# Moving the refills' up matrices of a MoE layer to ScalarE's DMA queue

## The chip, the cores and the metric

The kernel runs on one core of one Trainium2 chip. The metric is the device time of one execution in microseconds, lower is better; the number given for a kernel is the median of its runs.

## What is computed

One layer of a streaming encoder: a token mixer, a LayerNorm, a mixture of experts and a second LayerNorm, for 512 tokens of 1024 float32 values. Only the mixture of experts is touched. Each token is sent to 2 of 32 experts (4 groups of 8). An expert is a SwiGLU block with three matrices: gate and up of 1024 x 256, down of 256 x 1024, each 1 MB in float32.

```python
x = layer_norm(DEEPNORM_ALPHA * x + hybrid_mixer(x, ...))
for g in range(N_GROUPS):                       # 4 groups of 8 experts
    cw = combine * group_mask[..., g:g + 1]      # weights of the two chosen experts
    hid = silu(einsum('bsd,edf->bsef', x, w_gate[g])) * einsum('bsd,edf->bsef', x, w_up[g])
    y = y + einsum('bsef,efd->bsd', hid * cw[..., None], w_down[g])
x = layer_norm(DEEPNORM_ALPHA * x + y)
```

The kernel does not compute all experts for all tokens: it gives each expert 64 slots and gathers the tokens that chose it.

## The kernel before

Every engine has its own instruction stream, written out by hand, and semaphores order them. The mixer takes the first half of the time. Behind it the kernel routes the tokens, writes the rows of h to HBM, and runs a loop over the 32 experts, n = 0 to 31.

For expert n, GpSimd (POOL) gathers its 64 rows into `xe` (three buffers; `get`, line 498). TensorE turns them (`turn_x`, line 1317), VectorE scales and shifts them into `xeT`. `gate_up` (lines 1320 to 1331) multiplies them by both matrices in 8 steps each, lines 1328 and 1329, into the two halves of one PSUM bank; it waits for `s_gate_w[r]` and `s_up_w[r]`, the semaphores of the two loads into ring slot r, and counts `s_gu` when it is done. ScalarE (ACT) takes silu of the gate half (`silu`, line 698), VectorE multiplies by the up half, TensorE turns the product (line 1340), VectorE copies it, and `down` (line 1352) multiplies by the third matrix and counts `s_dn`. ACT copies out the first half of the result (`first_half_out`, line 705), VectorE the second (line 1022), and POOL scatters the rows to HBM (`put`, line 510).

TensorE's order in step n is: gate_up(n+1), turn_x(n+2), down(n), turn_hidden(n+1). ACT's is silu(n+1), then first_half_out(n).

The weights live in a ring of RING = 6 slots in SBUF, each with a gate, an up and a down matrix. Slots 0 to 5 are filled ahead of the loop. For experts 6 to 31 SyncE (SP) issues the refills (`refill`, lines 388 to 395), all on its one DMA queue: `one_before` (line 386) waits until the gate matrix of expert e-1 has landed, line 390 waits for `s_gu` of expert e-6, then gate and up are issued (lines 345, 348), line 394 waits for `s_dn` of expert e-6, and down is issued (line 351). 24 of the refills are in a register loop (`Fori`), the last two are unrolled. Once expert 29 is done SP also loads gain and shift of the second LayerNorm (lines 405, 406) into slot 5. When all puts have landed (`s_all`) SP reads the expert rows back and the second LayerNorm follows.

Of the kernel before, what the change touches and what calls it, by code (L numbers as in the profile page):

```python
# [29 lines left out]
ds = bass.ds  # L30


def build(nc, x, w_in, w_out, rel_bias, ln1_g, ln1_b, w_group, b_group, w_expert, b_expert,
# [14 lines left out]
    E = G * EG  # L48
# [5 lines left out]
    RING = 6  # L54
    EXPERT_ROUNDS = E // RING
# [20 lines left out]
    with ExitStack() as ctx:  # L76
# [17 lines left out]
        def sem(name):  # L94
            return ctx.enter_context(nc.semaphore(name))
# [98 lines left out]
        gate_w, up_w, down_w = [], [], []  # L194
# [63 lines left out]
        s_up_w = [sem(f"s_up_w{r}") for r in range(RING)]  # L258
# [18 lines left out]
        w_up_v = w_up.rearrange("l g e (p c) f -> p (l g e) (c f)", p=P)  # L277
# [26 lines left out]
        def _(sp):  # L304
# [36 lines left out]
            def expert_matrix(r, e, which):  # L341

                one = slice(e, e + 1) if isinstance(e, int) else ds(e, 1)
                if which == 0:
                    sp.dma_start(gate_w[r][:, :, :].rearrange("p c f -> p (c f)"),
                                 w_gate_v[:, one, :].rearrange("p e n -> p (e n)")).then_inc(s_gate_w[r], 16)
                elif which == 1:
                    sp.dma_start(up_w[r][:, :, :].rearrange("p c f -> p (c f)"),
                                 w_up_v[:, one, :].rearrange("p e n -> p (e n)")).then_inc(s_up_w[r], 16)
                else:  # L350
                    sp.dma_start(down_w[r][:, :, :],
                                 w_down_v[:, one, :, :].rearrange("p e b d -> p (e b) d")).then_inc(s_down_w[r], 16)
# [35 lines left out]
            def refill(r, e):  # L388
                sp.wait_ge(s_gu, e + (1 - RING))
                sp.nop(nofuse=True)  # L390
                expert_matrix(r, e, 0)
                expert_matrix(r, e, 1)
                sp.wait_ge(s_dn, e + (1 - RING))
                sp.nop(nofuse=True)
                expert_matrix(r, e, 2)

            with sp.Fori(1, EXPERT_ROUNDS) as rd:
                for r in range(RING):
                    one_before(r, rd)
                    refill(r, rd * RING + r)  # L400
            for e in range(RING * EXPERT_ROUNDS, E):
                one_before(e % RING, e // RING)
                refill(e % RING, e)
# [162 lines left out]
        def _(act):  # L566
# [126 lines left out]
            def silu(q, n):  # L693

                act.wait_ge(s_gu, n + 1)
                if not isinstance(n, int) or n >= 2:
                    act.wait_ge(s_prod, n - 1)
                nc.scalar.activation(silu_g[SLOTS:2 * SLOTS, q, :], GATE[q], ACT.Silu).then_inc(s_silu, 1)  # L698

            def first_half_out(q, n, put_uses):  # L700

                act.wait_ge(s_dn, n + 1)
                if not isinstance(n, int) or n >= 2:
                    act.wait_ge(s_put[q], 16 * put_uses)
                nc.scalar.activation(y_rows[0:SLOTS, q, 0:D // 2], DN[q][0], ACT.Copy).then_inc(s_ya, 1)  # L705

            def step(n, q, put_uses, more=True):

                if more:
                    silu(1 - q, n + 1)  # L710
                first_half_out(q, n, put_uses)

            silu(0, 0)
            for n in range(RING):
                step(n, n % 2, n // 2)
            with act.Fori(1, EXPERT_ROUNDS) as rd:
                for r in range(RING):
                    step(rd * RING + r, r % 2, rd * (RING // 2) + r // 2)
            for n in range(RING * EXPERT_ROUNDS, E):
                step(n, n % 2, n // 2, more=n + 1 < E)  # L720
            act.wait_ge(s_passes, 1)
            n_passes = act.value_load(passes_i[0:1, 0:1], min_val=0, max_val=S // SLOTS)
            with act.If(n_passes > 1):
                with act.Fori(1, n_passes) as ps:
                    with act.Fori(0, E) as e:
                        n = E * ps + e
# [685 lines left out]
```

## Time and profile before

| | us |
|---|---|
| median of 3 runs | 614.65 |
| lowest and highest | 612.13, 616.31 |
| profiled execution | 614.14 |
| its span, first to last instruction | 612.3 |

| stretch of the span | what runs |
|---|---|
| 0 to about 290 us | token mixer and its projections |
| 290 to 316 | first LayerNorm, routing, slots |
| 316 to 572 | the loop over the experts |
| 572 to 612.3 | last put, read-back, second LayerNorm, output |

PE is busy 507.1 us of the span, VectorE 271.2, POOL 190.5, ACT 159.1. The DMA engines moved 140.07 MB, of which the experts' matrices are 96 times 1 MiB. Busy times are sums over a whole stretch; whether an engine or the memory sets the pace has to be read where a wait ends last. The mean granted clock of TensorE was 0.927 of full speed.

### The profile page before, as it was taken

The page shows a single profiled execution, that of the slowest core. Times are in us where ns is not written, and L with a number is a line of the kernel's source. Part 1 is how long each engine was busy: PE and PEld are TensorE (multiplying, and loading weights), DVE is VectorE, ACT ScalarE, POOL GpSimd, SP SyncE. Part 2 cuts the span into 40 slices and gives each one's busy share as a digit, 9 for nine tenths or more (in the row PEclk, how much of TensorE's full clock was granted, in tenths as well). Part 3 has the DMA queues.
Part 4 walks back from the last instruction along what each step waited for, and adds up shares of the span by engine and source line. Part 5 has one row for each costly group of instructions (what it writes and reads, how often), then busy time and mean ns, then how long its engine had stood idle before and what let it go on. Part 6 is the DMA issues. An engine that isn't in the chain of part 4 may idle for free. (4 is left out here: it accounts for less than half of the span.)

```text
span 612.3 us, 8770 instructions
## 1 busy us (share of the span) xinstructions
PE 507.1 (83%) x3136; PEld 347.7 (57%) x3136; DVE 271.2 (44%) x453; ACT 159.1 (26%) x312; POOL 190.5 (31%) x213
## 2 busy tenths in 40 slices
PE   4999999999999977998559999999977968887200
PEld 4887776667666745886435556656554644554000
DVE  2301187778656645006522773333423223233187
ACT  4222345454544532225201111111111011011131
POOL 4443536545131310440141443332222221221123
PEclk9999999999999977999759999999989899899755
DMA  7433223312112132599917999999999999998352
GB/s 250 130 103 104 69 70 109 68 43 70 35 35 70 60 144 107 210 347 368 365 57 266 381 385 373 383 385 372 368 377 377 388 366 350 395 393 334 107 225 114
DMA packets 52606, 140.07 MB, mean 229 GB/s; under 512 B 11344, under 2 KB 27744, under 8 KB 44384
## 3 DMA queue, kind: packets, MB, share of 16 engines
q1 hardware_dynamic: 47120, 130.21, 57.8%
q0 software_dynamic: 5456, 9.47, 4.8%
q8 instruction: 18, 0.29, 0.2%
q14 instruction: 12, 0.10, 0.1%
HBM read 135.45 MB, written 12.60 MB: 242 GB/s over the span
## 5 line engine op out<-in xcount | busy, mean ns | idle before, releaser
L1328 PE MATMUL bank<-gate_w,xeT 128*64 128x256 f32 x512 | 125.8, 402 | 20.7 <-DMA up_w<-in_w_up 19.5
L1329 PE MATMUL bank<-up_w,xeT 128*64 128x256 f32 x512 | 126.5, 404 | 0.0
L462 POOL TENSOR_TENSOR w_lo<-raw,w_hi 128x1024 fp32r<-128x1024 f32 x32 | 80.6, 2517 | 130.7 <-ACT w_hi L575 130.7
L1328 PEld LDWEIGHTS bank<-gate_w,xeT 128*64 128x64 f32 x512 | 71.6, 145 | 49.8 <-issue 24.6
L990 DVE TENSOR_TENSOR xeT<-bank,gain_T 128x512 f32<-128x512 f32 x32 | 22.1, 691 | 147.4 <-PE bank L1317 147.4
L510 POOL DMA_INDIRECT expert_rows<-y_rows,idx_put x32 | 31.5, 986 | 162.6 <-DVE y_rows L1022 153.0
L1329 PEld LDWEIGHTS bank<-up_w,xeT 128*64 128x64 f32 x512 | 71.6, 145 | 0.0
L1352 PE MATMUL bank<-down_w,hidT 128*64 128x512 f32 x256 | 62.0, 604 | 0.9 <-issue 0.9
L1125 PE MATMUL bank<-xT_hi,w_hi 128*128 128x512 f32 x128 | 53.4, 417 | 0.8 <-ACT values L594 0.8
L698 ACT ACTIVATE silu_g<-bank 64x256 f32<-64x256 f32 x32 | 12.0, 375 | 157.6 <-PE bank L1329 157.6
L1127 PE MATMUL bank<-xT_lo,w_hi 128*128 128x512 f32 x128 | 50.5, 395 | 0.0
L1126 PE MATMUL bank<-xT_hi,w_lo 128*128 128x512 f32 x128 | 50.4, 393 | 0.0
L575 ACT ACTIVATE w_hi<-raw 128x1024 fp32r<-128x1024 f32 x32 | 33.9, 1058 | 62.0 <-PE bank L1127 47.6
L1317 PEld LDWEIGHTS bank<-ident,xe 64*128 64x128 f32 x256 | 30.6, 200 | 19.2 <-issue 19.2
L1317 PE MATMUL bank<-ident,xe 64*128 64x64 f32 x256 | 35.0, 279 | 7.3 <-DMA xe<-h_rows,idx_get 5.7
L705 ACT ACTIVATE y_rows<-bank 64x512 f32<-64x512 f32 x32 | 18.9, 591 | 80.6 <-PE bank L1352 80.6
L498 POOL DMA_INDIRECT xe<-h_rows,idx_get x32 | 31.2, 975 | 26.7 <-POOL idx_get L495 25.5
L778 DVE TENSOR_TENSOR_SCAN fail<-fail 128x512 f32<-128x512 f32 (+3 forms) x32 | 27.0, 882 | 24.0 <-POOL fail L473 23.8
L1125 PEld LDWEIGHTS bank<-xT_hi,w_hi 128*128 128x128 f32 x128 | 24.0, 188 | 17.8 <-issue 11.4
L615 ACT ACTIVATE wT<-bank 128x512 f32<-128x512 f32 (+3 forms) x64 | 24.3, 431 | 35.9 <-PE bank L1186 35.6
L1125 PE MATMUL bank<-w_hi,yT_hi 128*128 128x512 f32 x64 | 26.4, 412 | 4.3 <-POOL w_lo L462 4.3
L1199 PE MATMUL bank<-wT,values 128*64 128x128 f32 x320 | 25.5, 290 | 4.2 <-ACT wT L615 4.2
(153 smaller groups left out, 778.5 us busy)
## 6 DMA issues: line engine op xcount, KB each, us to landing
gate_w<-in_w_gate SPq DMA_DIRECT2D x32, 1024.0 KB, 8.6
up_w<-in_w_up SPq DMA_DIRECT2D x32, 1024.0 KB, 11.5
down_w<-in_w_down SPq DMA_DIRECT2D x32, 1024.0 KB, 13.9
raw<-in_w_in SPq DMA_DIRECT2D x24, 512.0 KB, 3.8
raw<-in_w_out SPq DMA_DIRECT2D x8, 512.0 KB, 3.4
hx<-in_x SPq DMA_DIRECT2D x4, 512.0 KB, 5.2
h_rows<-hx SPq DMA_DIRECT2D x4, 512.0 KB, 11.1
first_y<-expert_rows SPq DMA_DIRECT2D x4, 512.0 KB, 6.8
```

What stands on the lines that cost most here:

```text
L462: nc.gpsimd.tensor_tensor(w_lo[:, slot, :], raw[:, slot, :], w_hi[:, slot, :].bitcast(F32), ALU.subtract).then_inc(s_lo, 1)
L498: pool.indirect_dma_start(out=xe[:, a, :], out_offset=None, in_=h_dram, in_offset=bass.IndirectOffsetOnAxis(ap=idx_get[:, a:a + 1], axis=0 ...
L510: pool.indirect_dma_start(out=y_dram, out_offset=bass.IndirectOffsetOnAxis(ap=idx_put[:, q:q + 1], axis=0), in_=y_rows[0:SLOTS, q, :], in_ ...
L575: nc.scalar.activation(w_hi[:, slot, :], raw[:, slot, :], ACT.Copy).then_inc(s_hi, 1)
L778: ins = nc.vector.tensor_tensor_scan(f, f, f, 1.0, ALU.mult, ALU.min)
L1125: nc.tensor.matmul(dst, a_hi, b_hi, start=start, stop=False)
L1126: nc.tensor.matmul(dst, a_lo, b_hi, start=False, stop=False)
L1127: return nc.tensor.matmul(dst, a_hi, b_lo, start=False, stop=stop)
L1317: mm = nc.tensor.transpose(XE[:, c, :], xe[:, a, c::KD], ident[0:SLOTS, 0:SLOTS])
L1328: nc.tensor.matmul(GATE[q], xeT[:, q, c, :], gate_w[r][:, c, :], start=(c == 0), stop=(c == KD - 1))
L1329: mm = nc.tensor.matmul(UP[q], xeT[:, q, c, :], up_w[r][:, c, :], start=(c == 0), stop=(c == KD - 1))
L1352: mm = nc.tensor.matmul(DN[q][j], hidT[:, q, b, :], down_w[r][:, b, j * 512:(j + 1) * 512], start=(b == 0), stop=(b == FB - 1))
```

## The change

SP no longer issues the up matrix of a refill. ACT does, on its own DMA queue: in step n, behind silu(n+1) and ahead of first_half_out(n), it issues the up matrix of expert n+6 into slot n mod 6. There is no wait of its own on that DMA; silu(n+1) has waited for gate_up(n+1), so gate_up(n) has left the slot. The wait for the previous expert's gate matrix (`one_before`) stays on SP and so holds gate and down only. ACT's register loop gets a round less, and steps 24 to 31 are unrolled; the loads of slots 0 to 5 stay with SP. The number of DMAs and their sizes are unchanged.

```diff
@@ SP
                 sp.wait_ge(s_gu, e + (1 - RING))
                 sp.nop(nofuse=True)
                 expert_matrix(r, e, 0)
-                expert_matrix(r, e, 1)
                 sp.wait_ge(s_dn, e + (1 - RING))
                 sp.nop(nofuse=True)
                 expert_matrix(r, e, 2)
@@ ACT
-            def step(n, q, put_uses, more=True):
+            def refill_up(n, r):
+                one = slice(n + RING, n + RING + 1) if isinstance(n, int) else ds(n + RING, 1)
+                act.dma_start(up_w[r][:, :, :].rearrange("p c f -> p (c f)"),
+                              w_up_v[:, one, :].rearrange("p e n -> p (e n)")).then_inc(s_up_w[r], 16)
+
+            def step(n, r, put_uses, more=True):
+                q = r % 2
                 if more:
                     silu(1 - q, n + 1)
+                if not isinstance(n, int) or n + RING < E:
+                    refill_up(n, r)
                 first_half_out(q, n, put_uses)
 
             silu(0, 0)
             for n in range(RING):
-                step(n, n % 2, n // 2)
-            with act.Fori(1, EXPERT_ROUNDS) as rd:
+                step(n, n % RING, n // 2)
+            with act.Fori(1, EXPERT_ROUNDS - 1) as rd:
                 for r in range(RING):
-                    step(rd * RING + r, r % 2, rd * (RING // 2) + r // 2)
-            for n in range(RING * EXPERT_ROUNDS, E):
-                step(n, n % 2, n // 2, more=n + 1 < E)
+                    step(rd * RING + r, r, rd * (RING // 2) + r // 2)
+            for n in range(RING * (EXPERT_ROUNDS - 1), E):
+                step(n, n % RING, n // 2, more=n + 1 < E)
```

## Rows read from the trace of the kernel before

**Rows 1.** The page's slices: busy tenths in 40 equal parts of the span.
```profile
PE   4999999999999977998559999999977968887200
...
DMA  7433223312112132599917999999999999998352
```

**Rows 2.** Windows of the expert loop: busy us per engine, granted clock, DMA share, GB/s.
```profile
349.00:444.00 95.00, 91.22 (x664) 55.72 (x662) 42.56 (x71) 12.55 (x26) 32.24 (x54) 1.00 1.01 378
444.00:529.00 85.00, 67.63 (x454) 41.86 (x453) 26.52 (x49) 9.28 (x19) 21.00 (x37) 0.94 0.99 374
```

**Rows 3.** Timeline of ACT: start, duration, what; in brackets the idle time before.
```profile
327.46 0.38 ACT L698 ACTIVATE silu_g<-bank 64x256 f32<-64x256 f32 x1 [4.50 <-PE bank L1329]
...
391.23 0.38 ACT L698 ACTIVATE silu_g<-bank 64x256 f32<-64x256 f32 x1 [3.51 <-PE bank L1329]
394.13 0.59 ACT L705 ACTIVATE y_rows<-bank 64x512 f32<-64x512 f32 x1 [2.53 <-PE bank L1352]
398.31 0.38 ACT L698 ACTIVATE silu_g<-bank 64x256 f32<-64x256 f32 x1 [3.58 <-PE bank L1329]
...
534.40 0.38 ACT L698 ACTIVATE silu_g<-bank 64x256 f32<-64x256 f32 x1 [6.96 <-PE bank L1329]
...
566.88 0.38 ACT L698 ACTIVATE silu_g<-bank 64x256 f32<-64x256 f32 x1 [4.19 <-PE bank L1329]
```

**Rows 4.** Timeline of PE: starts of gate_up(18), (27), (31), and its end.
```profile
446.47 0.40 PE L1328 MATMUL bank<-gate_w,xeT 128*64 128x256 f32 x1 [1.57 <-DMA up_w<-in_w_up]
...
529.00 0.40 PE L1328 MATMUL bank<-gate_w,xeT 128*64 128x256 f32 x1 [1.72 <-DMA up_w<-in_w_up]
529.24 0.38 PE L1328 MATMUL bank<-gate_w,xeT 128*64 128x256 f32 x1
...
529.74 0.63 PE L1328 MATMUL bank<-gate_w,xeT 128*64 128x256 f32 x1
...
563.17 0.40 PE L1328 MATMUL bank<-gate_w,xeT 128*64 128x256 f32 x1 [0.62 <-DMA up_w<-in_w_up]
...
569.72 1.94 PE L1352 MATMUL bank<-down_w,hidT 128*64 128x512 f32 x8 [0.89 <-issue]
```

**Rows 5.** Waits of PE, 316 to 572 us: total us, times, longest.
```profile
PE bank L1328 <- DMA up_w<-in_w_up: 19.5, 12, 3.5
```

**Rows 6.** Start of the chain that ended last: start us, us, what.
```profile
573.29 0.90 DMA expert_rows<-y_rows,idx_put
```

**Rows 7.** Timeline of SP's DMA issues: experts 6, 10 and 19.
```profile
322.76 0.35 SPq L345 DMA_DIRECT2D gate_w<-in_w_gate  x1
323.20 0.38 SPq L348 DMA_DIRECT2D up_w<-in_w_up  x1
330.46 0.38 SPq L351 DMA_DIRECT2D down_w<-in_w_down  x1
...
358.48 0.33 SPq L345 DMA_DIRECT2D gate_w<-in_w_gate  x1
358.90 0.38 SPq L348 DMA_DIRECT2D up_w<-in_w_up  x1
359.45 0.38 SPq L351 DMA_DIRECT2D down_w<-in_w_down  x1
...
443.00 0.33 SPq L345 DMA_DIRECT2D gate_w<-in_w_gate  x1
```

**Rows 8.** Waits of SP's queue, 316 to 572 us: total us, times, longest.
```profile
SPq L386 <- DMA gate_w<-in_w_gate: 168.0, 24, 8.8
```

**Rows 9.** The up matrix's DMA issues: duration ns min/median/max.
```profile
L348 SPq DMA_DIRECT2D up_w<-in_w_up x32: 374/383/1687, 224.2 to 553.2; - x32
```

**Rows 10.** Windows at the start of the refills, columns as in rows 2.
```profile
326.00:328.00 2.00, 2.00 (x20) 1.32 (x17) 0.00 (x0) 0.38 (x1) 0.00 (x0) 1.00 1.01 422
328.00:330.00 2.00, 2.00 (x12) 0.78 (x11) 1.30 (x2) 0.00 (x0) 0.00 (x0) 1.00 0.68 279
330.00:332.00 2.00, 1.71 (x16) 0.98 (x16) 1.41 (x4) 0.59 (x1) 0.00 (x0) 1.00 0.41 57
332.00:334.00 2.00, 2.00 (x22) 1.35 (x20) 0.00 (x0) 0.00 (x0) 1.14 (x2) 1.00 0.86 350
334.00:336.00 2.00, 2.00 (x18) 1.26 (x16) 0.41 (x1) 0.38 (x1) 1.16 (x2) 1.00 1.05 420
```

**Rows 11.** From DMA issue to landing: the gate matrix, then the gathers of xe.
```profile
DMA to landing us min/median/max: 4.7/8.6/13.9
...
DMA to landing us min/median/max: 2.8/7.0/8.2
```

## The prediction

> **What bounds the kernel now.** The reading goes from the page's slices to the expert loop and then to its end. The page's slices show one long stretch, from about 320 us to 565 us of 612.3, where the 16 DMA engines are nine tenths busy or more while TensorE shows 8s and 9s [rows 1]; this is the loop over 32 experts, each reading three matrices of 1 MB (gate, up, down). Two limits lie close together there, and the windows part them [rows 2]. From 349 to 444 the DMA share is 1.01 at 378 GB/s and PE is busy 91.22 of 95 us: PE still lives on the ring of six slots that was filled ahead, and an expert takes it 7.08 us (silu starts at 391.23 and 398.31 [rows 3]). From 444 to 529 the share is 0.99 and PE has fallen to 67.63 of 85: the ring is empty. The first start that waits for a matrix is expert 18 at 446.47, the last is expert 31 at 563.17 [rows 4]: 13 experts, 39 matrices, 116.7 us, 2.99 us for a matrix and 8.98 for an expert. In all PE waits 12 times for an up matrix, 19.5 us [rows 5]. So the loop's end is the end of the weight stream: gate_up(31) starts when up(31), next to last in the stream, lands. From that start to the end the chain is PE, the last put, the read-back and the second LayerNorm; PE's last matmuls run at 569.72 and the chain starts at 573.29 with the put [rows 4, 6]. That tail does not touch what is changed, and I carry it over as it is.
>
> SP is no bottleneck: it issues the three DMAs of a refill in about 1.4 us and then waits at line 386 for the previous gate matrix, 168.0 us in 24 waits [rows 7, 8].
>
> **The change part by part.** *Issue time.* SP loses one DMA_DIRECT2D a refill, 26 of them, median 383 ns [rows 9], so 10 us of issuing; all of it lies in front of 168.0 us of waiting, worth 0. ACT gains the same 26. They go behind silu(n+1) and in front of the half copy of line 705, where ACT idles 2.53 us for PE [rows 3]; 0.38 us (the longest on SP was 1.69 [rows 9]) fits. Without that cover it would delay line 705, behind which the put waits, and with two steps of slack there the loop would still not feel it. The silu is ahead of the issue, so the chain silu, product, turn is untouched. Cost 0; bounds 0 and 26 x 0.38 = 10 us if each lay on the path, which the 2.53 us exclude. *New condition.* up(n+6) was issued once gate_up(n) was done and gate(n+5) had landed. Now it asks for gate_up(n+1), one step later, and for no landing at all. gate and down keep the old pacing: gate(e) goes out when gate(e-1) has landed.
>
> *Start of the refills.* gate(6) and up(6) are issued at 322.76 and 323.20, down(6) at 330.46 [rows 7]. up(6) now waits for gate_up(1), whose silu starts at 327.46 [rows 3]: issue near 327.9, 4.7 us later. The DMA engines already idle in this place (share 0.68, 0.41, 0.86 in the three windows from 328 to 334 [rows 10]). Before: two matrices run from 322.8, then a hole. After: one matrix until 327.5 (gate's shortest landing is 4.7 us [rows 11]), a hole to 329.8 (4.7 less a transfer of 2.85 leaves 1.9 us from issue to data), then up(6) for 2.85 us into 332.7, where the rest already queues. About 0.7 to 1 us of stream is lost and never made good, since the engines are full afterwards: +1.0 us, bounds 0 and 2.
>
> *Running ahead.* In the PE-bound part an up matrix is now issued every 7.08 us, PE's pace, while gate and down get what the ups leave. Gates 10 to 19 were issued from 358.48 to 443.00 [rows 7], 9.39 us an expert, 3.13 a matrix. With ups taking 3.13 of every 7.08 us (0.44), gate plus down need 6.26 / 0.56 = 11.2 us an expert, against 7.08 at which PE uses them. gate(7) has then about 26 us of slack (lands near 340, wanted at 366); at 4.1 us an expert it is gone at expert 13 or 14 instead of 18. From there PE starts on gate landings while four or so finished ups lie unused in SBUF. The ring's bytes are the same, but they are held as ups that cannot be used alone.
>
> *The ledger at the end.* Count matrices landed from expert 6 on. Before, gate_up(n) could start with n-5 gates, n-6 downs, n-5 ups: 3n-16, so 65 at n=27 (529.00) and 77 at n=31 (563.17) [rows 4]: 34.17 / 12 = 2.85 us each. After, gate_up(n) starts with gate(n): n-5 gates, n-6 downs, and the ups through n+3 or n+4. up(n+4) is issued when silu(n-1) starts, 3.6 to 5.3 us behind that expert's start (the matmuls of 563.17 and of the slow 529.00 [rows 3, 4]) plus 0.4, and has data 1.9 us later, some 6.2 us into a period of 9: with half the engines it is about half in. So 3n-12.5, which is 3.5 matrices more, 10.0 us. That alone would cost nothing at n=31, where no up is left to run ahead: the total is 77 either way. But the backlog has to be worked off by PE. gate_up(27) starts at 529.0 + 1.0 + 10.0 = 540.0. Half an up, gate(28) and down(27) are left before gate(28): 2.5 matrices, 7.1 us, just PE's pace. Behind that only gate and down come, 5.7 us an expert, and PE cannot follow: it takes 7.08. gate_up(31) starts at 540.0 + 4 x 7.08 = 568.3, against 563.17: **+5.1 us**. The tail follows unchanged.
>
> *How the two queues share the engines* decides the 3.5, and no row shows two queues of 1 MB transfers. The nearest: a gather on the software queue lands in 2.8 us at its shortest and 7.0 in the median beside the full SP queue [rows 11], slowed but not by several matrices. With a third of the engines or strict order of arrival the lead is 3 (gate_up(31) at 566.9, +3.7); with all of them for the ups it is 4 (+6.5). I take a half. The Trainium skill's DMA: Bandwidth & Descriptors, "Queues, rings and completion order", says each DMA engine goes round between the queues that have work, a packet at a time, which would give the half; by strict order the sum would be +3.7. No row of before shows it.
>
> *SP's shallower queue.* When gate(e-1) lands, SP had up and down left behind it, 5.7 us of work; now only down, 2.85 us, to cover 1.9 us until gate(e) has data. Covered by 0.9 us, and in mid-loop an up is flowing as well. I take 0; above it, see the rivals.
>
> *Clock.* 4 of the 12 waited-for starts ran part of their matmuls at granted 1.2 GHz (0.63 us against 0.38 in the expert of 529.00 [rows 4]; such an expert takes 5.3 us instead of 3.6). Before, the DMA wait swallowed these 1.7 us. In the last four experts, now at PE's pace, each would cost its 1.7. PE doesn't idle there, and no expert from 349 to 444 showed it (granted clock 1.00 [rows 2]), so I take 0; bound 2 x 1.7 = 3.4.
>
> Sum: +5.1 on the profiled execution's 614.14 (span 612.3 and 1.8 around it), 619.2. The median of the runs shown is 0.5 above that execution, so 619.8.
>
> **The rivals.** *R1, more bytes through two queues (the other side).* If a second queue fills what one leaves, the stream gets faster. For it: with little gather traffic the windows from 326 to 336 reach 422 and 420 GB/s [rows 10] against 374 to 378 [rows 2]. Against it: the engines are at 0.99 to 1.01 with one queue, so nothing is idle to be filled. If it ran at 420, 10% faster, the 214 us from 349 to 563 would shrink by up to 21, and PE's 7.08 becomes the floor; at 5%, minus 10.7 plus 5 gives 608 to 609. It ends below 614 from a gain of 2.5% on. The Trainium skill's same page, "Issuing engines are not separate DMA queues", says all issuers run on the same 16 DMA engines and only sequencer time is saved; by that R1 is 0, and the share of 0.99 agrees.
>
> *R2, hidden anyway.* Ups don't gain a lead because their queue gets its turn late, or PE works off the backlog: only the 1 us of the start is left, 615.6. For it: the total of 96 matrices is unchanged. Against: the only limit on the ups is PE.
>
> *R3, gaps on SP's queue.* The 16 engines don't end a gate together; where one is over 0.9 us ahead it runs dry before the next gate. At 0.4 us in each of 21 handoffs (experts 7 to 27) +8.4, with the 5.1 together 628. For it: only one matrix of cover. Against: only engines that are ahead run dry, and the slowest sets the landing.
>
> **How the numbers follow.** Forecast's mechanism 0.55, R1 0.10, R2 0.15, R3 0.20. 1% is 6.1 us, about what a measurement of this kernel can tell from no change. The forecast's own range is 617 to 624 (lead 3 to 4, start 0 to 2, one slow expert); about two thirds of it lies within 1%, so 0.35 same and 0.20 slower. R2 is same, R3 slower, R1 faster 0.07 and same 0.03. Together faster 0.07, same 0.53, slower 0.40. Range 613.5 to 628: it takes R2, R1's mild part and R3 to 0.4 us.
>
> **What would show it.** gate_up starts wait on gate_w, not up_w, the first near expert 14 (410 to 420 us); PE's DMA waits near 25 us, none behind expert 28; last four starts 7.1 us apart; DMA share below 0.9 after about 555 while PE is full; an up matrix issued by ACT right behind each silu, five experts ahead of PE. The step on running ahead is wrong if PE first waits at expert 17 or 18, the sharing if ups land in under 5 or over 9 us, R1 shows as over 385 GB/s in mid-loop, R3 as a share under 0.97 there.

## The result and the profile after

| | before | after |
|---|---|---|
| median, first comparison (6 runs each) | 615.0 | 622.04 |
| median, second comparison (35 and 12 runs) | 613.82 | 618.63 |
| profiled execution | 614.14 | 619.54 |
| its span | 612.3 | 617.5 |

The ratio to the kernel before is 1.0106 (95% interval 1.0064 to 1.0148) in the first comparison and 1.0054 (1.0022 to 1.0086) in the second. The change makes the kernel slower, by about half a per cent to one per cent. The forecast was 619.8, within 613.5 to 628.

In five of the fourteen profiled executions below the expert loop starts 7 to 9 us later, because the part in front of it took longer. Distances inside the loop are therefore compared: from the start of gate_up(1) to that of gate_up(31), which also leaves out how long gate_up(0) ran at the lower clock. It is 563.17 - 323.73 = 239.4 us before and 568.55 - 322.99 = 245.6 after, 6.1 us more; the profiled executions differ by 5.4.

TensorE's starts of gate_up in the profile after, for experts 13, 14, 27 and 28 to 31 (start, duration, what, idle time before):

```profile
408.59 0.40 PE L1336 MATMUL bank<-gate_w,xeT 128*64 128x256 f32 x1 [0.52 <-DMA gate_w<-in_w_gate]
...
419.30 0.40 PE L1336 MATMUL bank<-gate_w,xeT 128*64 128x256 f32 x1 [3.55 <-DMA gate_w<-in_w_gate]
...
538.26 0.40 PE L1336 MATMUL bank<-gate_w,xeT 128*64 128x256 f32 x1 [2.47 <-DMA gate_w<-in_w_gate]
...
547.06 0.40 PE L1336 MATMUL bank<-gate_w,xeT 128*64 128x256 f32 x1
...
554.14 0.40 PE L1336 MATMUL bank<-gate_w,xeT 128*64 128x256 f32 x1
...
561.32 0.40 PE L1336 MATMUL bank<-gate_w,xeT 128*64 128x256 f32 x1
...
568.55 0.40 PE L1336 MATMUL bank<-gate_w,xeT 128*64 128x256 f32 x1 [0.16 <-issue]
```

The first waits come at experts 13 and 14 instead of 18 [rows 4], they are for a gate matrix and never for an up, and behind expert 27 there is none: the starts of the last four experts are 7.08, 7.18 and 7.23 us apart, PE's own pace, where in the profile of before experts 29, 30 and 31 each waited for an up. The waits of PE in the loop, total us, times, longest:

```profile
PE bank L1336 <- DMA gate_w<-in_w_gate: 22.3, 9, 4.9
```

It is 22.3 us against 19.5 [rows 5], in fewer and longer pieces. Why the pieces are long is seen in the issues. SP's, of the gates of experts 18 to 21:

```profile
447.12 0.33 SPq L345 DMA_DIRECT2D gate_w<-in_w_gate  x1
...
454.90 0.33 SPq L345 DMA_DIRECT2D gate_w<-in_w_gate  x1
...
462.91 0.33 SPq L345 DMA_DIRECT2D gate_w<-in_w_gate  x1
...
475.15 0.33 SPq L345 DMA_DIRECT2D gate_w<-in_w_gate  x1
```

and ACT's in the same stretch, of ups 22 to 24:

```profile
452.54 0.34 ACTq L709 DMA_DIRECT2D up_w<-in_w_up  x1
...
459.73 0.34 ACTq L709 DMA_DIRECT2D up_w<-in_w_up  x1
...
467.29 0.34 ACTq L709 DMA_DIRECT2D up_w<-in_w_up  x1
```

A gate goes out when the one before has landed, so the distances are landing times: 7.8, 8.0, then 12.2 us. The reading that fits, argued from this order and not tested by itself: after a long wait PE does two or three experts in quick succession, each of them releases an up, and these ups push the next gate back by 4 us; then PE waits, no up is issued, and the gates come quickly again. This swing repeats every three experts (447.12, 475.15, 503.28) and was not in the forecast.

DMA share and rate of the loop (columns as in rows 2), the start of the refills, the middle, and the end:

```profile
327.00:329.00 2.00, 2.00 (x15) 1.04 (x13) 1.04 (x2) 0.09 (x1) 0.00 (x0) 1.00 0.49 135
...
349.00:444.00 95.00, 86.02 (x610) 52.49 (x606) 41.03 (x69) 12.18 (x25) 29.24 (x51) 0.98 1.02 377
444.00:529.00 85.00, 67.81 (x453) 41.46 (x455) 25.13 (x45) 8.69 (x18) 20.49 (x37) 0.92 0.98 366
...
545.00:550.00 5.00, 4.76 (x38) 2.90 (x36) 2.48 (x5) 0.59 (x1) 1.12 (x2) 1.00 0.68 265
```

The hole at the start is there still, only earlier, 0.49 from 327 to 329 where before has 0.41 from 330 to 332 [rows 10]. The first part of the middle streams 377 GB/s as before [rows 2]; PE is busy 86.02 us of it instead of 91.22. From 545 to 550 there is a dip to 0.68, where before has 0.99; the lowest 5 us of before in this place are 0.82, from 550 to 555.

The end shows who is late there. The changed kernel's DMA engines just before gate_up(31), which starts at 568.55 in this profile, and in a second profile of the same kernel, where it starts at 567.86:

```profile
564.00:566.00 2.00, 2.00 (x20) 1.46 (x16) 0.00 (x0) 0.38 (x1) 0.00 (x0) 1.00 1.01 408
566.00:568.00 2.00, 1.89 (x9) 0.43 (x8) 1.88 (x4) 0.07 (x1) 0.00 (x0) 1.00 0.16 62
...
565.00:568.00 3.00, 2.66 (x16) 1.06 (x16) 2.51 (x5) 0.59 (x1) 0.00 (x0) 1.00 0.00 0
```

The last matrices have landed and the engines stand empty (0.16, and 0.00 in the second profile) while PE still works on the experts before. The weight stream ends about 243.4 and 241.7 us behind gate_up(1); before, down(31) landed at 565.6, that is 241.9 behind it. So the stream is at most 1.5 us later than before, and gate_up(31) is 5 to 6 us later.

### The profile page after: what moved, and what is told of

It reads as the page before. It is cut to its first block and busy times, and to the rows that moved or that the text cites. A ratio compares the mean times of both kernels' runs of the same rounds, so it can differ in the third digit from the quotient of the medians.

```text
span 617.5 us, 8769 instructions
## 1 busy us (share of the span) xinstructions
PE 508.7 (82%) x3136; PEld 347.7 (56%) x3136; DVE 270.8 (44%) x453; ACT 159.1 (26%) x312; POOL 190.5 (31%) x213
## 3 DMA queue, kind: packets, MB, share of 16 engines
q10 hardware_dynamic: 3744, 27.26, 12.2%
## 5 line engine op out<-in xcount | busy, mean ns | idle before, releaser
L1336 PE MATMUL bank<-gate_w,xeT 128*64 128x256 f32 x512 | 128.3, 408 | 24.4 <-DMA gate_w<-in_w_gate 22.3
L1337 PE MATMUL bank<-up_w,xeT 128*64 128x256 f32 x512 | 129.0, 410 | 0.0
## 6 DMA issues: line engine op xcount, KB each, us to landing
h_rows<-hx SPq DMA_DIRECT2D x4, 512.0 KB, 11.2
```

The lines of the kernel that those rows point to most:

```text
L1336: nc.tensor.matmul(GATE[q], xeT[:, q, c, :], gate_w[r][:, c, :], start=(c == 0), stop=(c == KD - 1))
L1337: mm = nc.tensor.matmul(UP[q], xeT[:, q, c, :], up_w[r][:, c, :], start=(c == 0), stop=(c == KD - 1))
```

## The experiments

T1 is the theory of the forecast: ups run ahead of the gates, and at the end PE can't work off the backlog. T2: the second queue or SP's shallower one costs by itself. T3: what PE loses at its first waits is lost for good. T4: it is chance of the clock. The distances to gate_up(31), one profile each, and the ratios; the expectations count from gate_up(0) (that of the deeper queue from gate_up(1)), the text from gate_up(1):

| kernel | from gate_up(1), us | from gate_up(0), us | ratio to before (95%) |
|---|---|---|---|
| before; again | 239.4; 240.6 | 246.7; 246.6 | 1; 0.9975 (0.9933 to 1.0016) |
| changed; again | 245.6; 245.4 | 253.0; 252.7 | 1.0106 (1.0064 to 1.0148); 1.0054 (1.0022 to 1.0086) |
| ups three ahead; again | 242.2; 239.3 | 249.6; 246.6 | 1.0048 (1.0009 to 1.0086); 1.0031 (0.9980 to 1.0081) |
| six, late three ahead | 242.2 | 249.8 | 1.0040 (0.9998 to 1.0081) |
| four ahead on SP alone | 241.0 | 248.4 | 1.0023 (0.9986 to 1.0060) |
| ups and downs on ACT (4 runs) | 251.7 | 259.0 | 1.0199 (1.0133 to 1.0266) |
| changed, short last experts | 240.8 | 248.1 | work left out |
| changed, SP one gate deeper | 244.2 | 250.4 | 1.0048 (1.0019 to 1.0076) |
| three early downs on ACT; again | 235.7; 237.2 | 241.7; 244.4 | 0.9942 (0.9902 to 0.9982); 0.9936 (0.9888 to 0.9984) |
| the same with warm-up | 236.0 | 243.5 | 0.9947 (0.9913 to 0.9982) |

Two profiles of the same kernel differ by 0.2 to 2.8 us in the distance from gate_up(1), so a gap of 5 us counts and one of 1 us doesn't. The intervals of the ratios of the three kernels that hold the ups to three or four ahead, from the start or later, overlap with that of the changed kernel.

**The two kernels once more.**

> The changed kernel once more, beside the kernels below. The measure is the distance from the start of gate_up(0) to that of gate_up(31): 246.7 us in the profile of before (316.44 to 563.17), 253.0 in that of after (315.53 to 568.55). Theory T1 (ups run ahead, PE can't work off the backlog in the last experts): 251 to 255 again, last three distances 7.1 to 7.2 us, 5 to 6 us over the kernel before. Theory T2 (the second queue itself costs: fewer bytes per us or gaps when SP's queue has one matrix less behind a gate): the same distance, so this run does not part them. It is the base for the others.

> The kernel before, unchanged: how far the distance from gate_up(0) to gate_up(31) varies between profiles. 246.7 us the first time; if it repeats within 1 us, the 3 us of lead3 and the 1.7 us of ahead_sp are more than scatter, if it moves by 2 us or more they are not.

The changed kernel repeats within 0.2 us, with 7.18 and 7.21 us between its last starts; here gate_up(28) still waited 1.96 us for its gate, and only behind it is there no wait. Before moved by 1.2 us, and its last two starts didn't wait this time (expert 29 had run at the lower clock). The 5 to 6 us between the two kernels are real; a difference of 1 us would not be.

**Less running ahead.**

```diff
-                if not isinstance(n, int) or n + RING < E:
-                    refill_up(n, r)
+                if lead:
+                    refill_up(n, r, lead)
...
+            lead_at = lambda n: RING if n < 6 else 0 if n < 9 or n + 3 >= E else 3
```

> ScalarE issues the ups of experts 6 to 11 as in the changed kernel, none in steps 6 to 8, and from step 9 on only three experts ahead instead of six; SP is as in the changed kernel. T1: at the landing of gate(n) only half a matrix more has landed than before, so no backlog is left at the end; only the late start of the first up remains: distance 246.7 + 1 = 248, 1 us over before, and the last starts of gate_up are 8 to 9 us apart, waiting for gates. T2: both queues are used as in the changed kernel, so the distance stays near 253 and the time 5 us or more over before.

> lead3 once more. In its first profile gate_up(30) waited 4.92 us, ran 1.8 us longer at the lower clock, and gate_up(31) then waited for no gate. T1: the part of its loss that lasts is the 1 us of the late first up, the rest depends on whether a slow expert falls on the last two: distance 247.5 to 250, clearly below the 253 of the changed kernel. If it is 252 or more, the lead was not what cost.

> As the changed kernel through step 17 (ups six ahead), none in steps 18 to 20, three ahead from step 21. T1: up to expert 18 the same starts as in the changed kernel, first wait at expert 13 or 14 and gate_up(18) about 10 us later than before; behind that the gates catch up, gate_up(31) is bound by the stream again: distance 248, 1 to 2 us over before. A third theory T3 (what is lost at PE's first waits is lost for good) and T2 both expect 252 to 254 and 5 to 6 us.

(In the late variant the 6 and 9 of the diff are 18 and 21.) With three ahead from the start, the first waits moved back to expert 18, where they are before. The starts of gate_up(30) and (31), first profile:

```profile
555.53 0.64 PE L1338 MATMUL bank<-gate_w,xeT 128*64 128x256 f32 x1 [4.92 <-DMA gate_w<-in_w_gate]
...
564.45 0.40 PE L1338 MATMUL bank<-gate_w,xeT 128*64 128x256 f32 x1 [0.18 <-issue]
```

The starts are 8.92 us apart though the second waits for no matrix: expert 30 ran at the lower clock (0.64 us for the first matmul) and cost its 1.8 us openly. Without it the distance would be 240.4 at the least, and the repetition gives 239.3, the distance of before. So with three ahead, and both queues in use, nothing measurable of the stretch remains in that second profile, which speaks against T2 as the main cause. The late variant kept the first waits at experts 13 and 14 (gate_up(18) at 131.9 us behind gate_up(1), before 122.7), and still ended at 242.2, 3.3 us under the changed kernel: much of what was lost in the middle came back, against T3, though from gate_up(0) its 249.8 lies between T1's 248 and T3's 252. One of its last experts, 29, also ran at the lower clock with nothing behind it waiting. The times say less: medians of 617.3, 617.3 and 618.4 lie between 613.8 and 618.6, and their intervals hold the changed kernel's 1.0054. The two profiled executions of the kernel with three ahead, 615.13 and 613.52, were the second fastest of 12 and the fastest of 10, so their distances flatter it: by the medians a lead of three gives back only some 1.4 of 4.8 us.

**Running ahead on one queue.** The kernel before, with a new order on SP:

```diff
+                ahead = e if e < 13 else min(e + 4, E - 1, 13 + 2 * (e - 13) + 1)
+                while up_next <= ahead:
+                    sp.wait_ge(s_gu, up_next + (1 - RING))
+                    expert_matrix(up_next % RING, up_next, 1)
+                    up_next += 1
```

> The kernel before with one queue: SP issues everything, but from expert 13 on two ups per refill until they are four experts ahead of the gate, then up(e+4) with gate(e). T1: no second queue is needed for the loss: three more matrices at a gate's landing, gate_up(27) 8.6 us later than before, gate(28) behind up(31), then PE at 7.08: gate_up(31) at +4.2 us, distance about 251, 4 us over before, the last three starts 7.1 us apart. T2: one queue, so 246.7 and no loss.

A miss in size. The backlog did form: gate_up(27) came 211.2 us behind gate_up(1) against 205.3 and 206.5, and the end went at PE's pace,

```profile
550.32 0.40 PE L1324 MATMUL bank<-gate_w,xeT 128*64 128x256 f32 x1
...
557.50 0.40 PE L1324 MATMUL bank<-gate_w,xeT 128*64 128x256 f32 x1
...
564.73 0.40 PE L1324 MATMUL bank<-gate_w,xeT 128*64 128x256 f32 x1 [0.16 <-issue]
```

but the loss at gate_up(31) is 0.4 to 1.6 us, not 4.2. The size follows from the backlog: gate_up(27) was forecast 8.6 us late and came 4.7 to 5.9 late, and from 211.2 on four experts at 7.08 us end at 239.5, with the 1.3 us for which gate_up(28) waited at 240.8. Part of the smaller backlog may be a faster stream: 385 GB/s over the 104 us from 342 on, against 377, which is 2.2 us. Why it ran faster I can't say; this run neither shows nor excludes that running ahead alone costs on one queue.

**More running ahead.** Changed kernel, the downs of the refills on ACT too, behind first_half_out(n):

```diff
-                sp.wait_ge(s_dn, e + (1 - RING))
-                sp.nop(nofuse=True)
-                expert_matrix(r, e, 2)
...
                 first_half_out(q, n, put_uses)
+                if not isinstance(n, int) or n + RING < E:
+                    refill_down(n, r)
```

> The changed kernel, with the down matrices moved to ScalarE too, behind first_half_out(n), six ahead; only the gates stay with SP. T1: ups and downs both run ahead, about 7 matrices instead of 3.5 lie ready but unused at a gate's landing, first wait near expert 11 or 12, gate_up(27) near 20 us later than before, and then four or five experts at 7.08: distance from gate_up(0) to gate_up(31) near 246.7 + 13 to 15 = 260 to 262, total 13 to 15 us over before. T4 (the loss is chance: the stalls make the clock fall and one slow expert near the end stays exposed, 1.7 to 3 us, the rest is noise): distance 251 to 254. T2 (SP's queue runs dry behind a gate): SP has nothing behind a gate here, so also longer, but with a DMA share under 0.9 in mid-loop, where T1 has 0.97 or more up to expert 26.

The loss doubled, to 1.0199 and 251.7 us, 11.1 to 12.3 over before. From gate_up(0) it is 259.0 us, 1 us under T1's range, where T4 allowed 254 at most. Its windows:

```profile
444.00:500.00 56.00, 46.63 (x290) 27.55 (x286) 15.57 (x28) 5.20 (x11) 11.37 (x20) 0.85 1.02 389
...
545.00:560.00 15.00, 13.20 (x94) 8.02 (x90) 4.17 (x7) 1.34 (x3) 2.35 (x5) 0.95 0.69 240
560.00:580.00 20.00, 19.11 (x142) 12.13 (x142) 7.41 (x14) 2.90 (x6) 3.33 (x6) 1.00 0.51 177
```

In mid-loop the DMA engines are full, 1.02 and 389 GB/s, more than before: no gaps, so T2 falls here. Behind 545 they run below full (0.69 and 0.51) while PE is full: the picture of a backlog. The step of this expectation that failed is the place of the first wait, expert 17 (441.91) and not 11 or 12. The gates on their own queue came faster than I had them.

**A faster PE at the end.**

```diff
+                used = KD // 2 if isinstance(n, int) and n >= E - 4 else KD
-                for c in range(KD):
+                for c in range(used):
```

> The changed kernel, but gate_up of experts 28 to 31 leaves out the second half of its products (4 of 8 steps), so these experts take PE about 1.8 us less each, 5.3 instead of 7.1. Only the distance from gate_up(0) to gate_up(31) counts. T1: the starts of gate_up(28) and before are as in the changed kernel, and PE can now follow the stream, 5.7 us an expert: 3 x 1.4 to 1.8 us less, distance 248 to 249.5, starts 29 to 31 some 5.3 to 5.9 us apart. T2 and T3: the stream itself is late and gate_up(31) waits for gate(31), distance 252 to 253 as before.

```profile
545.32 0.46 PE L1337 MATMUL bank<-gate_w,xeT 128*64 128x256 f32 x1 [1.56 <-DMA gate_w<-in_w_gate]
...
552.11 0.42 PE L1337 MATMUL bank<-gate_w,xeT 128*64 128x256 f32 x1
...
557.91 0.43 PE L1337 MATMUL bank<-gate_w,xeT 128*64 128x256 f32 x1 [0.48 <-DMA gate_w<-in_w_gate]
...
563.49 0.43 PE L1337 MATMUL bank<-gate_w,xeT 128*64 128x256 f32 x1 [0.24 <-DMA gate_w<-in_w_gate]
```

The last starts are 5.80 and 5.58 us apart and wait for gates again, and the distance is 240.8 (248.1 from gate_up(0), forecast 248 to 249.5), as long as before. Of the 4.6 to 4.8 us gained over the changed kernel, 3.3 and 5.0 lie behind gate_up(28), which starts 222.7 us behind gate_up(1) here and 224.1 and 222.2 there. With the same loads and only the last four experts lighter, the whole loss is gone. With the empty engines in front of gate_up(31) above, this run shows where it arises: the stream of the changed kernel is about as early as that of before, and PE's pace in the last four experts is the bound. It is one profile.

**A deeper queue on SP.**

```diff
-                sp.wait_ge(s_gate_w[(r - 1) % RING], 16 * round_ + (16 if r >= 1 else 0))
+                sp.wait_ge(s_gate_w[(r - 2) % RING], 16 * round_ + (16 if r >= 2 else 0))
```

> The changed kernel, but SP waits for the gate of expert e-2 instead of e-1 before it issues gate(e) and down(e), so that gate(e-1) and down(e-1) still lie behind the gate that has landed. The order of the bytes on SP's queue is the same. Measured from gate_up(1), the distance to gate_up(31) was 239.4 and 240.6 us before, 245.6 and 245.4 in the changed kernel. If gaps on SP's queue are part of the loss, the DMA share in the last third of the loop rises from 0.98 to 0.99 or more, no dip like the 0.68 of 545 to 550 us is left, and the distance falls to 243 to 244.5, the time by 1 to 2.5 us. If the loss is only the backlog that PE can't work off, the distance stays at 245 to 246 whatever the queue's depth, and the last three starts stay 7.1 to 7.2 apart.

```profile
451.46:533.46 82.00, 65.95 (x450) 40.05 (x446) 25.11 (x45) 8.71 (x18) 21.60 (x38) 0.94 1.02 386
...
560.46:565.46 5.00, 5.00 (x40) 3.06 (x36) 1.41 (x3) 0.38 (x1) 1.12 (x2) 1.00 0.78 304
565.46:570.46 5.00, 4.66 (x40) 3.25 (x38) 1.38 (x3) 0.88 (x2) 1.11 (x2) 1.00 0.24 74
```

The gaps were real: in these 82 us the share went from 0.98 (1.00 in the second profile) to 1.02, the rate from 366 (374) to 386 GB/s, and the dip was gone. But the end moved by 1.3 us only, to 244.2 (forecast 243 to 244.5), and the median by 1.6, little more than the scatter, with the last starts 7.07 to 7.21 apart. The bulk of the stream is over 8 us before gate_up(31) starts at 573.67 (share 0.24). Most of what SP's shallower queue costs is covered by the backlog.

**A second queue where it helps.** The kernel before; ups stay with SP, ACT issues only the downs of experts 6 to 8:

```diff
+                if isinstance(e, int) and e < RING + 3:
+                    return
                 sp.wait_ge(s_dn, e + (1 - RING))
...
                 first_half_out(q, n, put_uses)
+                if isinstance(n, int) and n < 3:
+                    e = n + RING
+                    act.dma_start(down_w[n][:, :, :],
+                                  w_down_v[:, e:e + 1, :, :].rearrange("p e b d -> p (e b) d")
+                                  ).then_inc(s_down_w[n], 16)
```

> The kernel before, but the downs of experts 6, 7 and 8 are issued by ScalarE behind first_half_out(0), (1), (2); everything else, all ups among it, stays with SP. SP no longer sits in the wait for down(0) with gate(7) and up(7) behind it. T1 (the loop's end is the end of the stream and only how the bytes are ordered and when they start counts): gate(7) goes out near 327.5 instead of 331.3, the hole of some 2.1 us in the DMA share from 328 to 334 closes, the distance falls by 2 us to 244.7, 0.3% faster. T2 (a second queue costs by itself): no gain or a loss, 246.7 or more.

> early_down once more. Its first profile had a distance of 241.7, 5 us below before, of which 1.2 us were a gate_up(0) that happened to run less of its time at the lower clock. T1: distance 242 to 244.5, 2.5 to 4 us faster than before; the part over the forecast 2 us was the clock if it is at 244.

```profile
329.20:347.20 18.00, 17.52 (x137) 10.18 (x135) 8.24 (x13) 2.10 (x5) 4.25 (x6) 1.00 0.97 378
```

These are the 18 us behind gate_up(1); before has 0.88 and 329 GB/s there. The hole is closed, the distances are 4.3 and 2.8 us under the mean of the two of before where 2 were forecast, and the kernel is 0.6% faster in both comparisons (medians 610.36 and 609.78). From gate_up(0) the repetition gives 244.4, so by its own expectation what the first profile had over 2 us was the clock; in part it was also a stream of 380 GB/s over 186 us where the repetition has 376. It beats both kernels. Nothing runs ahead for long here: first waits at experts 19 and 20, for ups as before.

> early_down with 12 matmuls on PE between the slots and turn_x(0), whose result is not used, so that gate_up(0) runs less of its 6.1 us at the lower clock. All refills hang on gate_up(0). If the clock rises before gate_up(0), it takes 3.6 us and refills start 2.5 us earlier: another 2 to 2.5 us, together 4 to 4.5 us under before. If the pause around turn_x lets the clock fall again or the matmuls hold up turn_x(0), no gain over early_down or 1 to 2 us lost.

The warm-up brought nothing. It aims at gate_up(0), so the distance from there counts: 243.5 us against 241.7 and 244.4 without it, and the median is 611.14 against 610.36. 12 of the 16 gate matmuls of gate_up(0) still ran at the lower clock, where the two profiles without warm-up have 5 and 11.

## Why the prediction was right

- **Issue time, 0.** Right. ACT's issue takes 0.34 us and stands at the silu's start (452.54 behind a silu at 452.40); line 704, the half copy's line in the changed kernel, idles 2.5 to 2.6 us for PE as before [rows 3].
- **Start, +1.0.** Right in place, too large. In the 20 us from 6 us behind gate_up(0) on, the DMA engines moved 297 GB/s against 309, and 300 in the second profile: 0.18 to 0.24 MB, 0.5 to 0.6 us.
- **Running ahead.** First waits forecast for expert 13 or 14, found there (14 in the second profile). The step under it holds too: gates 10 to 13 went out 11.0 us apart, forecast 11.2. By the packets of ACT's queue in the trace, the ups landed 4.5 to 10.8 us after issue, 8.1 in the median, over 9 only for some issued before 400 us; the last, up(31), landed at 540.2, 2 us behind the start of gate_up(27). gate_up(27) was forecast 223.6 us behind gate_up(0), and found at 222.7 and 220.5. So 3.5 matrices is near, on the high side.
- **The end at PE's pace.** gate_up(31) forecast 251.9 us behind gate_up(0), found at 253.0 and 252.7. The forecast had the last four steps at 7.08. The first of them took 8.80 (from 538.26), since expert 27 ran at the lower clock; this is the term I set to 0 with a bound of 3.4, and it cost 1.7. In the second profile expert 28 did the same. My reason, that PE doesn't idle there, overlooked that the clock is low behind the last wait and so inside the run of experts that nothing covers. That the sum comes so near is luck in part: gate_up(27) came 0.9 and 3.1 us earlier than forecast, and the four steps behind it took 30.3 and 32.2 us instead of 28.3, in the second profile with a wait of 1.96 us at expert 28.
- **SP's queue, 0.** The step failed in itself (366 GB/s and the dip to 0.68 at 545 to 550), but as the deeper queue showed, little of it reaches the end: 1.3 us.
- **The sign that failed.** The DMA share was to lie below 0.9 behind about 555 while PE is full. It was 0.98 and 0.96 from 555 to 565, and the engines were empty only in the last 2 us before gate_up(31), 3 to 4 in the second profile.
- **R1** (more bytes) did not happen in the changed kernel, 377 and 366 GB/s, in the second profile 376 and 373. The Trainium skill's DMA: Bandwidth & Descriptors, "Issuing engines are not separate DMA queues", gave it 0, and for the changed kernel the trace agrees.
- **R2** falls by the 5 to 6 us of distance, the last starts and the short last experts, **R3** was a part of the picture and not its cause.

What stays open: how many of the 5 to 6 us a lead of three takes away in time rather than in distance, since its medians show only 1.4 us; and why the stream ran faster with the ups ahead on SP alone.

## What to carry to other kernels

When a stage is bound by a stream whose pieces are needed in pairs, a queue that paces one half and not the other turns the buffer into pieces without a partner. The bytes stay the same and their end nearly so, but the consumer falls behind and pays at the end, when the supply gets quicker than it can follow; look at the last few steps, and ask whether they wait. What a second queue was good for here is the place where the first is blocked by a wait in front of work that is free to go, as in the 328 to 334 us hole. Three transfers on it were enough; other numbers were not tried.

## What the hardware showed beside

- The rate of the full DMA engines was not one number. Over 186 us in the middle of the loop it was 376 and 375 GB/s in the two profiles of before, 372 and 375 in the changed kernel, 381 with ups ahead on the same one queue, 384 with gates on one queue and ups and downs on the other, and 385 and 386 over the 104 and the 82 us of this stretch with the deeper SP queue, all at shares of 1.00 to 1.02. Two profiles of the kernel with three early downs gave 380 and 376, so the 381 alone says nothing. How much is outstanding may matter by 2%; it was not isolated.
- Each wait of over 3 us for a matrix, in whatever profile, was followed by 6 to 14 of the expert's 16 gate matmuls at granted 1.2 GHz (0.63 us instead of 0.38), which made the expert's matmuls take 1.4 to 2.9 us longer; of the waits of 1.5 to 3 us some were and some weren't.
